# A decoder layer on 8 cores: the embedding projection moved behind the gate's matmul and read from PSUM

## The chip, the cores and the metric

The kernel runs as one program on the 8 cores of one Trainium2 chip. Each core computes 64 of the 256 tokens for one half of the 2048 output columns. The metric is the device time in microseconds of the slowest core.

## The reference

A decoder layer with two attention mixers (NSA and DSA), their merge, an output projection and a per-layer embedding. Only the last two lines bear on the change:

```
h = RMSNorm(x);  proj = h @ w_in            # all projections of both mixers
y = sigmoid(mg_nsa) * (o_nsa @ w_up_nsa) + sigmoid(mg_dsa) * (o_dsa @ w_up_dsa)
x = x + y @ w_out                           # x2 in the kernel
x = x + (p @ w_ple_proj) * sigmoid(RMSNorm(x) @ w_ple_gate)
```

`x` is 256 x 2048 in float32, `p` is 256 x 256, `w_ple_proj` is 256 x 2048, `w_ple_gate` is 2048 x 2048.

## The kernel before

All weights are streamed once from HBM through `ring`, 11 slots of 128 partitions x 2048 float32 (1 MB each). The table `BLOCKS` (line 63) lists the blocks of weights with their number of transfers, in the order in which SP issues them (line 283) and PE uses them. A transfer takes the next slot, whatever its size; transfer c waits until PE has used transfer c - 11, counted by `chunk_used`. Before the end stand `out0` and `out1` (8 transfers of 1 MB each), then `ple` (one of 1 MB: the embedding's weights for the core's 1024 columns), then the gate in two parts: `ga`, the first 384 columns of each half-block, in 8 transfers of 768 KB, and `gb`, the last 128 columns, in 5 transfers (three of 512 KB, two of 256 KB).

A core's 1024 output columns are held as 512 columns on 128 partitions: partitions 0 to 63 hold the 64 tokens for the first 512 columns, partitions 64 to 127 the same tokens for the second 512. The helper `own` (line 861) multiplies one block: for each k-tile of 128 rows two matmuls (line 868), one for each half of the partitions, into one of four PSUM banks `acc`, which are taken in turn. Every matmul in float32 stands in the trace as two records, so 4 matmuls are 8 records.

Around the end of the kernel:

- `out0` and `out1` give `x2`, the residual stream (DVE, line 811), and its sum of squares (line 816). `x2` is transposed by PE in two parts (`x2_turned`) and scaled into `x2T` by DVE (line 822); the k-tiles 0 to 7 of the gate need the first part, 8 to 15 the second.
- The sum of squares is folded by a small matmul (line 1137, in the hook `during_gate`), copied by ACT (line 388) and turned into `half_rstd` by four POOL operations (lines 369 to 375).
- `ple`: PE multiplies `pT` with the embedding's weights, ACT copies the product from PSUM to the tile `ple`, times 0.5 (line 553).
- For `ga` and then `gb`: ACT takes tanh(gate x `half_rstd`) from PSUM into `g_t` (line 558), DVE forms (`g_t` + 1) x `ple` (line 834) and adds `x2` (line 837). This is the sigmoid in its tanh form.
- SP stores both halves of `ga`'s 384 columns and one half of `gb`'s 128 (line 288); ACT's queue stores the other half of `gb`'s (line 561). SP waits for all four, which ends the program.

The order on every engine is that of the code; engines are held together by semaphores written by hand.

Of the kernel before, what the change touches and what calls it, by code (L numbers as in the profile page):

```python
# [21 lines left out]
ALU = mybir.AluOpType  # L22
# [3 lines left out]
P = 128  # L26
# [37 lines left out]
          ("dq", 8), ("dk", 4), ("dz", 8), ("kw", 4), ("mg1", 8), ("mg2", 8), ("mg3", 8),  # L64
          ("un0", 4), ("ud0", 4), ("un1", 4), ("ud1", 4), ("out0", 8), ("out1", 8), ("ple", 1), ("ga", 8), ("gb", 5)]
START, END = {}, {}
# [6 lines left out]

GATES = {"ga": (slice(0, 384), (2,) * 8), "gb": (slice(384, N), (4, 4, 4, 2, 2))}

# [25 lines left out]
def build(nc, x_t, vec_d, p_t, w2_d, w_small, w_common, w_out, w_gate, w_ple, out):  # L101
# [8 lines left out]
    with ctx:  # L110
# [69 lines left out]
        x2T = sb("x2T", [P, KD, OWN])  # L180
        ple = sb("ple", [P, N])
        g_t = sb("g_t", [P, N])
# [72 lines left out]
        def bank_of(name, t=0):  # L255
            return (TURN[name] + t) % NACC
# [4 lines left out]
        for i in range(16):  # L261
            sources[START["out0"] + i] = w_out[i]
        sources[START["ple"]] = w_ple[0]
        at = 0
        for name, (cols, kts) in GATES.items():
            for i, n in enumerate(kts):
                size = n * 2 * (cols.stop - cols.start)
                sources[START[name] + i] = w_gate[:, at:at + size]
                at += size

# [3 lines left out]
        @block.sync  # L274
        def _(sp):
            for c in range(4):
                sp.dma_start(hT[:, 4 * c:4 * c + 4, :], x_t[c].rearrange("p (k t) -> p k t", t=T)).then_inc(x_in[c], 16)
            for c in range(N_CHUNKS):
                if c >= RING:

                    sp.wait_ge(chunk_used, c - RING + 1)
                src = sources[c]
                sp.dma_start(ring[:, c % RING, 0:src.shape[-1]], src).then_inc(landed[c % RING], 16)

            for n, name, half in ((0, "ga", 0), (0, "ga", 1), (1, "gb", 0)):
                cols = GATES[name][0]
                sp.wait_ge(out_ready, n + 1)
                sp.dma_start(out[:, half * N + cols.start:half * N + cols.stop],
                             g_t[half * OWN:(half + 1) * OWN, cols]).then_inc(stored, 16)
            sp.wait_ge(stored, 64)  # L290
# [88 lines left out]
        def _(act):  # L379
# [168 lines left out]
            for pr in range(2):  # L548
                turned(BT, T_Y + pr, yT[:, 8 * pr:8 * pr + 8, :].rearrange("p (h c) t -> p c h t", h=2),
                       aux[BT][:, :].rearrange("p (c h t) -> p c h t", c=4, h=2))  # L550
            b = bank_of("ple")
            act.wait_ge(chunk_used, END["ple"])
            s.activation(ple[:, :], acc[b][:, :], ACT.Copy, scale=0.5).then_inc(acc_out[b], 1)  # L553
            turned(BO, O_SS2, ss2[:, :], aux[BO][:, 0:2])
            act.wait_ge(ss2_step, 4)
            for name, (cols, _) in GATES.items():
                act.wait_ge(chunk_used, END[name])
                s.activation(g_t[:, cols], acc[bank_of(name)][:, 0:cols.stop - cols.start], ACT.Tanh, scale=half_rstd[:, 0:1]).then_inc(g_tanh, 1)
            act.wait_ge(out_ready, 2)
            cols = GATES["gb"][0]  # L560
            act.dma_start(out[:, N + cols.start:N + cols.stop], g_t[OWN:P, cols]).then_inc(stored, 16)
# [3 lines left out]
        def _(dve):  # L565
# [264 lines left out]

            dve.wait_ge(acc_out[bank_of("ple")], TURN["ple"] // NACC + 1)
            for n, (cols, _) in enumerate(GATES.values()):
                dve.wait_ge(g_tanh, n + 1)
                v.scalar_tensor_tensor(out=g_t[:, cols], in0=g_t[:, cols], scalar=1.0, in1=ple[:, cols], op0=ALU.add,
                                       op1=ALU.mult).then_inc(g_step, 1)
                dve.wait_ge(g_step, n + 1)
                v.tensor_tensor(g_t[:, cols], g_t[:, cols], x2[:, 0, cols], ALU.add).then_inc(out_ready, 1)


        @block.tensor  # L840
        def _(pe):
# [6 lines left out]
            def acc_free(name, t=0):  # L848
                turn = TURN[name] + t
                if name == "gb":  # L850

                    pe.wait_ge(x2_ready, 1)
                elif turn >= NACC:
                    pe.wait_ge(acc_out[turn % NACC], turn // NACC)
                return acc[turn % NACC]
# [268 lines left out]
            own("out1", yT, KD, during_out1)  # L1124
            pe.wait_ge(p_in, 16)
            own("ple", pT, 2)
            pe.wait_ge(drained[BT], T_X)

            def during_gate(i):
                if i == 0:  # L1130
                    x2_turned(1)
                if i == 1:
                    pe.wait_ge(drained[BT], T_X + 1)
                if i == 2:
                    pe.wait_ge(x2_ss, 2)
                    bank_free(BO, O_SS2)
                    mm.matmul(aux[BO][:, 0:2], fold2[:, :], ssp[:, :], start=True, stop=True).then_inc(filled[BO], 1)

            for name, hook in (("ga", during_gate), ("gb", None)):
                cols, kts = GATES[name]  # L1140
                own(name, x2T, KD, hook, kts, cols.stop - cols.start)

# [85 lines left out]
```

## Time and profile before

| | |
|---|---|
| median of 3 runs | 448.38 us (448.27 to 450.36) |
| profiled execution, span of the slowest core (core 5) | 453.6 us |
| spans of all cores in it | 451.7 to 453.6 us |
| bytes moved by the core | 147.55 MB, mean 325 GB/s |
| PE busy | 369.7 us (81%) |
| DVE, ACT, POOL busy | 111.2, 87.4, 18.6 us |

The profiled execution's own time is its span; it lies 5.2 us above the median of the runs without a profile. PE, PEld, DVE, ACT and POOL are the five compute rows of the profile (PEld is the weight load of TensorE); SPq and ACTq are the queues from which SP and ACT issue transfers. A row of the timeline begins with its start in us from the span's start and its length; in brackets stands how long the engine was idle before it and who ended that.

### The profile page before, as it was taken

To read this page: it belongs to the slowest core of one execution; us is meant where nothing else is said; L and a number is where in the kernel's file an instruction comes from. 1 tells how busy PE (TensorE), PEld (TensorE's weight loads), DVE (VectorE), ACT (ScalarE), POOL (GpSimd) and SP (SyncE) were. 2 spreads that over 40 slices of the span, in tenths; PEclk is the share of its full clock that TensorE was granted. 3 is DMA by queue.
4 is the path that set the end of the run, shared out by engine and by line. 5 is a ranking of instruction groups with operands and counts; after the bars stand their busy time and mean duration, and the time that the engine had idled before them with its cause. 6 is when DMAs were issued, how large, how long until landed. Compare 5 with 4: busy or idle time off the path is not lost.

```text
span 453.6 us, 4685 instructions; the slowest of 8 cores (451.7 to 453.6 us)
## 1 busy us (share of the span) xinstructions
PE 369.7 (81%) x1965; PEld 188.5 (42%) x1965; DVE 111.2 (25%) x231; ACT 87.4 (19%) x151; POOL 18.6 (4%) x49
## 2 busy tenths in 40 slices
PE   0599995999948998749999999999966676686656
PEld 0594333873306852227736844434411212131223
DVE  3915116290003410034214313233101010010101
ACT  3604024310113121032134112332100000000000
POOL 3001000004000010001010010000000000000010
PEclk9999997999997998988999999999999899999999
DMA  7999999999999999999999999999999999999992
GB/s 207 326 337 335 333 341 332 334 328 334 333 342 337 332 334 332 339 336 337 339 338 333 337 332 339 329 338 334 337 338 337 331 341 331 340 334 332 335 313 95
DMA packets 21941, 147.55 MB, mean 325 GB/s; under 512 B 2592, under 2 KB 2976, under 8 KB 5408
## 3 DMA queue, kind: packets, MB, share of 16 engines
q1 hardware_dynamic: 21408, 146.84, 96.7%
q10 hardware_dynamic: 512, 0.42, 0.4%
q8 instruction: 15, 0.25, 0.2%
q14 instruction: 6, 0.05, 0.0%
HBM read 146.99 MB, written 0.26 MB: 325 GB/s over the span
## 4 chain that ended last, share of the span: by engine, by line
DMA 44%; PE 43%; DVE 4%; issue 4%; ACT 3%; SPq 1%; POOL 0%; DVEq 0%; ACTq 0%
DMA ring<-in_w_common 22%; PE acc L868 14%; PE acc L887 7%; DMA ring<-in_w_out 7%; DMA ring<-in_w_ple 7%; PE acc L889 7%; PE acc L888 7%; DMA ring<-in_w_gate 5%; PE acc L923 3%; DMA ring<-in_w_small 3%; DVE w_lo L704 2%; PE aux_s L1040 1%; ACT prob L525 1%; ACT w_hi L409 1%; PE acc L903 1%
## 5 line engine op out<-in xcount | busy, mean ns | idle before, releaser
L868 PE MATMUL acc<-ring,h_own 128*64 128x512 f32 x576 | 134.1, 607 | 9.4 <-DMA ring<-in_w_common 9.4
L868 PEld LDWEIGHTS acc<-ring,h_own 128*64 128x64 f32 x576 | 38.5, 138 | 84.1 <-issue 72.0
L887 PE MATMUL acc<-w_hi,hT_hi 128*128 128x512 f32 x128 | 53.6, 419 | 16.0 <-DVE w_lo L704 16.0
L704 DVE TENSOR_TENSOR w_lo<-ring,w_hi 128x2048 fp32r<-128x2048 f32 x16 | 36.6, 2292 | 67.4 <-ACT w_hi L409 67.4
L889 PE MATMUL acc<-w_lo,hT_hi 128*128 128x512 f32 x128 | 52.6, 411 | 0.0
L888 PE MATMUL acc<-w_hi,hT_lo 128*128 128x512 f32 x128 | 52.5, 410 | 0.0
L868 PE MATMUL acc<-ring,yT 128*64 128x512 f32 x128 | 31.0, 604 | 15.7 <-DMA ring<-in_w_out 15.5
L868 PE MATMUL acc<-ring,oT 128*64 128x512 f32 x128 | 32.2, 631 | 14.0 <-DMA ring<-in_w_common 14.0
L409 ACT ACTIVATE w_hi<-ring 128x2048 fp32r<-128x2048 f32 x16 | 30.5, 1915 | 67.2 <-PE acc L889 39.4
L887 PEld LDWEIGHTS acc<-w_hi,hT_hi 128*128 128x128 f32 x128 | 25.8, 201 | 25.1 <-issue 19.4
L888 PEld LDWEIGHTS acc<-w_hi,hT_lo 128*128 128x128 f32 x128 | 25.8, 202 | 5.6
L889 PEld LDWEIGHTS acc<-w_lo,hT_hi 128*128 128x128 f32 x128 | 25.6, 200 | 5.9
L923 PE MATMUL acc<-ring,hT 128*128 128x64 f32 x64 | 13.9, 422 | 16.4 <-DMA ring<-in_w_small 16.4
L868 PEld LDWEIGHTS acc<-ring,oT 128*64 128x64 f32 x128 | 8.6, 142 | 36.8 <-DMA ring<-in_w_common 20.8
L868 PEld LDWEIGHTS acc<-ring,yT 128*64 128x64 f32 x128 | 8.0, 136 | 36.0 <-DMA ring<-in_w_out 21.4
L868 PE MATMUL acc<-ring,x2T 128*64 128x384 f32 (+1 forms) x128 | 16.1, 387 | 6.8 <-DMA ring<-in_w_gate 6.6
L923 PEld LDWEIGHTS acc<-ring,hT 128*128 128x128 f32 x64 | 13.7, 332 | 16.4 <-DMA ring<-in_w_small 16.4
L800 DVE SCALAR_TENSOR_TENSOR mg_t<-mg_t,acc 128x512 f32<-128x512 f32 x4 | 2.8, 688 | 46.3 <-PE acc L868 46.3
L868 PEld LDWEIGHTS acc<-ring,x2T 128*64 128x64 f32 x128 | 7.5, 136 | 15.0 <-DMA ring<-in_w_gate 8.6
L388 ACT ACTIVATE yT<-aux_t 128x512 f32<-128x512 f32 x2 | 1.2, 597 | 52.2 <-PE aux_t L912 52.2
L811 DVE TENSOR_SCALAR x<-acc 128x512 f32<-128x512 f32 x2 | 1.4, 692 | 37.9 <-PE acc L868 37.9
L553 ACT ACTIVATE ple<-acc 128x512 f32<-128x512 f32 x1 | 0.6, 597 | 45.3 <-PE acc L868 45.3
(192 smaller groups left out, 246.8 us busy)
## 6 DMA issues: line engine op xcount, KB each, us to landing
ring<-in_w_common SPq DMA_DIRECT2D x112, 1024.0 KB, 24.3
ring<-in_w_out SPq DMA_DIRECT2D x16, 1024.0 KB, 32.1
ring<-in_w_gate SPq DMA_DIRECT2D x8, 768.0 KB, 29.0
hT<-in_x_t SPq DMA_DIRECT2D x4, 512.0 KB, 9.6
ring<-in_w_gate SPq DMA_DIRECT2D x3, 512.0 KB, 23.7
ring<-in_w_ple SPq DMA_DIRECT2D x1, 1024.0 KB, 31.8
ring<-in_w_small SPq DMA_DIRECT2D x1, 832.0 KB, 13.1
ring<-in_w_gate SPq DMA_DIRECT2D x2, 256.0 KB, 19.3
```

The source lines that it names most:

```text
L409: s.activation(w_hi[:, i % HI, :], ring[:, c % RING, :], ACT.Copy).then_inc(w_rounded, 1)
L525: s.activation(prob[:, br, :], prob[:, br, :], ACT.Exp, bias=neg_mx[:, br:br + 1], accum_out=rowsum[:, br + 1 if br < 2 else 3:br + 2 if b ...
L704: v.tensor_tensor(w_lo[:, slot, :], ring[:, slot, :], w_hi[:, i % HI, :].bitcast(F32), ALU.subtract).then_inc(w_split, 1)
L800: v.scalar_tensor_tensor(out=g, in0=g, scalar=1.0, in1=acc[b][:, :], op0=ALU.add, op1=ALU.mult).then_inc(acc_out[b], 1)
L811: v.tensor_scalar(x2[:, pr, :], acc[b][:, :], 0.5, None, ALU.mult).then_inc(x2_ready, 1)
L868: e = mm.matmul(o[half * OWN:(half + 1) * OWN, 0:width], src[:, kt, :], w[:, (2 * k + half) * width:(2 * k + half + 1) * width], start=(kt ...
L887: mm.matmul(o[t][:, :], high, w_hi[:, i % HI, cols], start=(kt == 0), stop=False)
L888: mm.matmul(o[t][:, :], low, w_hi[:, i % HI, cols], start=False, stop=False)
L889: e = mm.matmul(o[t][:, :], high, w_lo[:, slot, cols], start=False, stop=(kt == KD - 1))
L903: e = mm.matmul(o[tile * NBP:(tile + 1) * NBP, 0:HID], xf[:, kv, pos, :], w[:, k * HID:(k + 1) * HID], start=(pos < 4), stop=(pos >= CLEN ...
L923: mm.matmul(o[:, t * ID:(t + 1) * ID], hT[:, kt, t * P:(t + 1) * P], w[:, kt * SMALL:kt * SMALL + ID], start=(kt == 0), stop=(kt == KD - 1))
L1040: e = mm.matmul(aux[b][half * OWN:(half + 1) * OWN, out_cols], stationary[:, half * OWN:(half + 1) * OWN], moving[half], start=starts[0], ...
```

## The change

- `ple` leaves its place between `out1` and the gate. The gate comes directly behind `out1`, undivided: 8 transfers of 1 MB, each contiguous in HBM, into one group of 512 columns.
- The embedding's weights come last, in two transfers: `pa`, 384 columns (768 KB), and `pb`, 128 columns (256 KB). Each is two k-tiles deep, 4 matmuls.
- ACT no longer copies `ple`. It takes one tanh over 512 columns once the gate is done.
- DVE forms `gate_half` = 0.5 x (tanh + 1) over 512 columns, then for `pa` and for `pb`: the product of PSUM and `gate_half`, and the sum with `x2`.
- The hook `during_gate` waits for the second part of `x2T` behind chunk 3 instead of chunk 1.
- The stores stay as they were, with `pa` and `pb` in place of `ga` and `gb`.

```diff
-          ("un0", 4), ("ud0", 4), ("un1", 4), ("ud1", 4), ("out0", 8), ("out1", 8), ("ple", 1), ("ga", 8), ("gb", 5)]
+          ("un0", 4), ("ud0", 4), ("un1", 4), ("ud1", 4), ("out0", 8), ("out1", 8), ("gate", 8), ("pa", 1), ("pb", 1)]
...
-GATES = {"ga": (slice(0, 384), (2,) * 8), "gb": (slice(384, N), (4, 4, 4, 2, 2))}
+PLES = {"pa": slice(0, 384), "pb": slice(384, N)}
...
-            b = bank_of("ple")
-            act.wait_ge(chunk_used, END["ple"])
-            s.activation(ple[:, :], acc[b][:, :], ACT.Copy, scale=0.5).then_inc(acc_out[b], 1)
             turned(BO, O_SS2, ss2[:, :], aux[BO][:, 0:2])
             act.wait_ge(ss2_step, 4)
-            for name, (cols, _) in GATES.items():
-                act.wait_ge(chunk_used, END[name])
-                s.activation(g_t[:, cols], acc[bank_of(name)][:, 0:cols.stop - cols.start], ACT.Tanh, scale=half_rstd[:, 0:1]).then_inc(g_tanh, 1)
+            act.wait_ge(chunk_used, END["gate"])
+            s.activation(g_t[:, :], acc[bank_of("gate")][:, :], ACT.Tanh, scale=half_rstd[:, 0:1]).then_inc(g_tanh, 1)
...
-            dve.wait_ge(acc_out[bank_of("ple")], TURN["ple"] // NACC + 1)
-            for n, (cols, _) in enumerate(GATES.values()):
-                dve.wait_ge(g_tanh, n + 1)
-                v.scalar_tensor_tensor(out=g_t[:, cols], in0=g_t[:, cols], scalar=1.0, in1=ple[:, cols], op0=ALU.add,
-                                       op1=ALU.mult).then_inc(g_step, 1)
+            dve.wait_ge(g_tanh, 1)
+            v.tensor_scalar(gate_half[:, :], g_t[:, :], 1.0, 0.5, ALU.add, ALU.mult).then_inc(g_step, 1)
+            for n, (name, cols) in enumerate(PLES.items()):
+                dve.wait_ge(chunk_used, END[name])
                 dve.wait_ge(g_step, n + 1)
+                v.tensor_tensor(g_t[:, cols], acc[bank_of(name)][:, 0:cols.stop - cols.start], gate_half[:, cols],
+                                ALU.mult).then_inc(g_step, 1)
+                dve.wait_ge(g_step, n + 2)
                 v.tensor_tensor(g_t[:, cols], g_t[:, cols], x2[:, 0, cols], ALU.add).then_inc(out_ready, 1)
...
-            pe.wait_ge(p_in, 16)
-            own("ple", pT, 2)
             pe.wait_ge(drained[BT], T_X)
...
-                if i == 1:
+                if i == 3:
                     pe.wait_ge(drained[BT], T_X + 1)
...
-            for name, hook in (("ga", during_gate), ("gb", None)):
-                cols, kts = GATES[name]
-                own(name, x2T, KD, hook, kts, cols.stop - cols.start)
+            own("gate", x2T, KD, during_gate)
+            pe.wait_ge(p_in, 16)
+            for name, cols in PLES.items():
+                own(name, pT, 2, None, (2,), cols.stop - cols.start)
```

How the instructions stand on three engines (a row: line, operation, output <- inputs, shape, number in a row, and the semaphores waited for).

On PE, behind the last transposes of `y`, before the change:

```order
L868 MATMUL acc<-ring,yT 64x512 x20
L868 MATMUL acc<-ring,pT 64x512 x4
L868 MATMUL acc<-ring,x2T 64x384 x4
L912 MATMUL aux_t<-ident,x 128x128 x4
L868 MATMUL acc<-ring,x2T 64x384 x8
L1137 MATMUL aux_o<-ssp,fold 128x2
L868 MATMUL acc<-ring,x2T 64x384 x20
L868 MATMUL acc<-ring,x2T 64x128 x32
```

and after it:

```order
L866 MATMUL acc<-ring,yT 64x512 x20
L866 MATMUL acc<-ring,x2T 64x512 x4
L910 MATMUL aux_t<-ident,x 128x128 x4
L866 MATMUL acc<-ring,x2T 64x512 x8
L1133 MATMUL aux_o<-ssp,fold 128x2
L866 MATMUL acc<-ring,x2T 64x512 x20
L866 MATMUL acc<-ring,pT 64x384 x4
L866 MATMUL acc<-ring,pT 64x128 x4
```

The 4 matmuls with `pT` have moved from before the gate to the end, as 4 + 4 narrower ones; the gate's 64 narrower ones have become 32 of 512 columns.

On DVE, at the end, before:

```order
L822 TENSOR_TENSOR x2T<-aux_t,vec 128x4x2x64 [waits filled_t]
L834 SCALAR_TENSOR_TENSOR g_t<-g_t,ple 128x384 [waits g_tanh,acc_out2]
L837 TENSOR_TENSOR g_t<-g_t,x 128x384 [waits g_step]
L834 SCALAR_TENSOR_TENSOR g_t<-g_t,ple 128x128 [waits g_tanh]
L837 TENSOR_TENSOR g_t<-g_t,x 128x128 [waits g_step]
```

and after:

```order
L818 TENSOR_TENSOR x2T<-aux_t,vec 128x4x2x64 [waits filled_t]
L828 TENSOR_SCALAR gate_half<-g_t 128x512 [waits g_tanh]
L832 TENSOR_TENSOR g_t<-acc,gate_half 128x384 [waits g_step,chunk_used]
L835 TENSOR_TENSOR g_t<-g_t,x 128x384 [waits g_step]
L832 TENSOR_TENSOR g_t<-acc,gate_half 128x128 [waits g_step,chunk_used]
L835 TENSOR_TENSOR g_t<-g_t,x 128x128 [waits g_step]
```

The last four now wait for matmuls (`chunk_used`), where the 128-column product waited for ACT's tanh; one operation more stands ahead of them.

On SP's queue, the last transfers before:

```order
L283 DMA ring<-in_w_out 128x2048 [waits chunk_used] x16
L283 DMA ring<-in_w_ple 128x2048 [waits chunk_used]
L283 DMA ring<-in_w_gate 128x1536 [waits chunk_used] x8
L283 DMA ring<-in_w_gate 128x1024 [waits chunk_used] x3
L283 DMA ring<-in_w_gate 128x512 [waits chunk_used] x2
L288 DMA out_cols<-g_t 64x384 [waits out_ready] x2
L288 DMA out_cols<-g_t 64x128 [waits out_ready]
```

and after:

```order
L283 DMA ring<-in_w_out 128x2048 [waits chunk_used] x16
L283 DMA ring<-in_w_gate 128x2048 [waits chunk_used] x8
L283 DMA ring<-in_w_ple 128x1536 [waits chunk_used]
L283 DMA ring<-in_w_ple 128x512 [waits chunk_used]
L288 DMA out_cols<-g_t 64x384 [waits out_ready] x2
L288 DMA out_cols<-g_t 64x128 [waits out_ready]
```

The embedding's weights have moved behind the gate's, and there are 10 transfers behind `out1` instead of 14.

## Rows read from the trace of the kernel before

**Rows 1.** The page: span, DMA share and rate in 40 slices, chain by engine.

```profile
span 453.6 us, 4685 instructions; the slowest of 8 cores (451.7 to 453.6 us)
...
DMA  7999999999999999999999999999999999999992
GB/s 207 326 337 335 333 341 332 334 328 334 333 342 337 332 334 332 339 336 337 339 338 333 337 332 339 329 338 334 337 338 337 331 341 331 340 334 332 335 313 95
...
DMA 44%; PE 43%; DVE 4%; issue 4%; ACT 3%; SPq 1%; POOL 0%; DVEq 0%; ACTq 0%
```

**Rows 2.** Busy time by stretch, core 5; the first row names the columns.

```profile
core 5: us, PE busy (x) PEld busy (x) DVE busy (x) ACT busy (x) POOL busy (x), PEclk, DMA share, GB/s
...
380.00:415.00 35.00, 23.32 (x114) 7.25 (x115) 2.08 (x4) 0.60 (x1) 0.00 (x0) 1.00 1.00 335
...
434.00:440.00 6.00, 3.74 (x22) 1.33 (x24) 0.00 (x0) 0.00 (x0) 1.00 (x4) 1.00 0.98 309
446.90:447.80 0.90, 0.87 (x16) 0.85 (x16) 0.87 (x2) 0.00 (x0) 0.00 (x0) 1.00 0.09 34
```

**Rows 3.** SP's last two loads: timeline, and time from issue to landing.

```profile
428.64 0.86 SPq L283 DMA_DIRECT2D ring<-in_w_gate  x1
...
DMA to landing us min/median/max: 20.1/20.1/20.1
...
430.86 0.77 SPq L283 DMA_DIRECT2D ring<-in_w_gate  x1
...
DMA to landing us min/median/max: 18.5/18.5/18.5
```

**Rows 4.** Timeline of the end: start, length, engine, line, operation, [idle before].

```profile
421.22 1.94 PE L868 MATMUL acc<-ring,yT 128*64 128x512 f32 x8 [1.23 <-DMA ring<-in_w_out]
...
423.21 0.69 DVE L811 TENSOR_SCALAR x<-acc 128x512 f32<-128x512 f32 x1 [14.16 <-PE acc L868]
...
426.39 0.60 ACT L553 ACTIVATE ple<-acc 128x512 f32<-128x512 f32 x1 [45.29 <-PE acc L868]
...
444.37 3.65 PE L868 MATMUL acc<-ring,x2T 128*64 128x384 f32 x40 [0.65 <-DMA ring<-in_w_gate]
...
445.99 0.58 ACT L558 ACTIVATE g_t<-acc,half_rstd 128x384 f32<-128x384 f32 x1 [12.22 <-PE acc L868]
...
447.27 0.56 DVE L837 TENSOR_TENSOR g_t<-g_t,x 128x384 f32<-128x384 f32 x1
...
448.18 1.97 PE L868 MATMUL acc<-ring,x2T 128*64 128x128 f32 x32 [0.15 <-DMA ring<-in_w_gate]
450.19 0.37 ACT L558 ACTIVATE g_t<-acc,half_rstd 128x128 f32<-128x128 f32 x1 [3.62 <-PE acc L868]
450.59 0.29 DVE L834 SCALAR_TENSOR_TENSOR g_t<-g_t,ple 128x128 f32<-128x128 f32 x1 [2.77 <-ACT g_t L558]
450.92 0.29 DVE L837 TENSOR_TENSOR g_t<-g_t,x 128x128 f32<-128x128 f32 x1
451.24 0.54 ACTq L561 DMA_DIRECT2D out_cols<-g_t  x1
```

**Rows 5.** The stores: KB and us to landing; lengths of SP's three issues (ns).

```profile
out_cols<-g_t SPq DMA_DIRECT2D x2, 96.0 KB, 2.2
...
out_cols<-g_t SPq DMA_DIRECT2D x1, 32.0 KB, 1.8
out_cols<-g_t ACTq DMA_DIRECT2D x1, 32.0 KB, 2.0
...
L288 SPq DMA_DIRECT2D out_cols<-g_t x3: 467/549/571, 447.9 to 451.2; - x3
```

**Rows 6.** DVE operations by line: ns min/median/max, first and last start.

```profile
L800 DVE SCALAR_TENSOR_TENSOR mg_t<-mg_t,acc x4: 686/688/689, 335.7 to 373.7; 128x512 f32<-128x512 f32 x4
...
L804 DVE TENSOR_TENSOR y<-mg_t x2: 691/692/692, 349.2 to 374.5; 128x512 f32<-128x512 f32 x2
...
L583 DVE TENSOR_SCALAR x_own<-hT,vec x4: 346/348/353, 7.3 to 17.8; 128x256 f32<-128x256 f32 x4
```

More of the change, by code:

```diff
@@ L180, in build @@
         x2T = sb("x2T", [P, KD, OWN])
-        ple = sb("ple", [P, N])
+        gate_half = sb("gate_half", [P, N])
         g_t = sb("g_t", [P, N])
@@ L262, in build @@
             sources[START["out0"] + i] = w_out[i]
-        sources[START["ple"]] = w_ple[0]
+        for i in range(8):
+            sources[START["gate"] + i] = w_gate[i]
         at = 0
[L265 to L269, printed above, removed]
+        for name, cols in PLES.items():
+            size = 4 * (cols.stop - cols.start)
+            sources[START[name]] = w_ple[:, at:at + size]
+            at += size
         block = ctx.enter_context(nc.Block())
@@ L283, in _ @@
                 sp.dma_start(ring[:, c % RING, 0:src.shape[-1]], src).then_inc(landed[c % RING], 16)
-            for n, name, half in ((0, "ga", 0), (0, "ga", 1), (1, "gb", 0)):
-                cols = GATES[name][0]
+            for n, name, half in ((0, "pa", 0), (0, "pa", 1), (1, "pb", 0)):
+                cols = PLES[name]
                 sp.wait_ge(out_ready, n + 1)
@@ L550, in _ @@
                        aux[BT][:, :].rearrange("p (c h t) -> p c h t", c=4, h=2))
-            b = bank_of("ple")
-            act.wait_ge(chunk_used, END["ple"])
-            s.activation(ple[:, :], acc[b][:, :], ACT.Copy, scale=0.5).then_inc(acc_out[b], 1)
             turned(BO, O_SS2, ss2[:, :], aux[BO][:, 0:2])
             act.wait_ge(ss2_step, 4)
-            for name, (cols, _) in GATES.items():
-                act.wait_ge(chunk_used, END[name])
-                s.activation(g_t[:, cols], acc[bank_of(name)][:, 0:cols.stop - cols.start], ACT.Tanh, scale=half_rstd[:, 0:1]).then_inc(g_tanh, 1)
+            act.wait_ge(chunk_used, END["gate"])
+            s.activation(g_t[:, :], acc[bank_of("gate")][:, :], ACT.Tanh, scale=half_rstd[:, 0:1]).then_inc(g_tanh, 1)
             act.wait_ge(out_ready, 2)
-            cols = GATES["gb"][0]
+            cols = PLES["pb"]
             act.dma_start(out[:, N + cols.start:N + cols.stop], g_t[OWN:P, cols]).then_inc(stored, 16)
@@ L849, in acc_free @@
                 turn = TURN[name] + t
-                if name == "gb":
+                if name == "pb":
                     pe.wait_ge(x2_ready, 1)
@@ L1137, in during_gate @@
                     mm.matmul(aux[BO][:, 0:2], fold2[:, :], ssp[:, :], start=True, stop=True).then_inc(filled[BO], 1)
-            for name, hook in (("ga", during_gate), ("gb", None)):
-                cols, kts = GATES[name]
-                own(name, x2T, KD, hook, kts, cols.stop - cols.start)
+            own("gate", x2T, KD, during_gate)
+            pe.wait_ge(p_in, 16)
+            for name, cols in PLES.items():
+                own(name, pT, 2, None, (2,), cols.stop - cols.start)
 CORES = 8
@@ L1161, in compress, with ple_blocks @@
         return np.asarray(w[0]).reshape(4, 8, P, HID).transpose(0, 2, 1, 3).reshape(4, P, CHUNK)
-    def gate_blocks(w):
-        w = w.reshape(KD, P, 2, N).transpose(1, 0, 2, 3)
-        return np.concatenate([w[..., cols].reshape(P, -1) for cols, _ in GATES.values()], axis=1)
+    def ple_blocks(w):
+        w = w.reshape(2, P, 2, N).transpose(1, 0, 2, 3)
+        return np.concatenate([w[..., cols].reshape(P, -1) for cols in PLES.values()], axis=1)
     shared = {"c1": compress(cmp_w1_k), "c2": compress(cmp_w1_v)}
@@ L1197 @@
             "w_out": np.ascontiguousarray(np.concatenate([_chunks(wo[:, own], 2), _chunks(wo[:, other], 2)], axis=0)),
-            "w_gate": gate_blocks(np.concatenate([wg[own, own], wg[other, own]], axis=0)),
-            "w_ple": np.ascontiguousarray(_chunks(wp[:, own], 2)),
+            "w_gate": np.ascontiguousarray(_chunks(np.concatenate([wg[own, own], wg[other, own]], axis=0), 2)),
+            "w_ple": ple_blocks(wp[:, own]),
         })
```

## The prediction

> **What bounds the kernel now.** I read the page first, from the span to the DMA slices to the chain of waits. The DMA engines are at nine tenths or more in 38 of 40 slices, and the data comes at about 335 GB/s throughout; DMA also has the largest share of the chain [rows 1]. So the kernel streams its weights, and everything ahead of the last bytes is paid for by the stream. The change moves the same bytes: behind `out1` come 1 MB of `ple` and 8 MB of gate, before and after. What can change is the rate of those 9 MB and what follows the last of them.
>
> Next, the stretches near the end [rows 2]. From 380 to 415 us the DMA share is 1.00 at 335 GB/s; from 434 to 440 it is 0.98 at 309 GB/s; at 446.9 to 447.8 the share is only 0.09, little more than one engine of sixteen (0.0625). The stream does not stop for all engines at once: the last one alone brings the ends of the last transfers. The granted clock is 1.00 in all three, TensorE's upper level.
>
> When the last bytes land follows from the issues [rows 3]: the last gate transfer but one (256 KB) is issued at 428.64 and lands 20.1 us later, at 448.7; the last is issued at 430.86 and lands 18.5 us later, at 449.4. I call 449.4 L. Two transfers of 256 KB lie 0.7 us apart here.
>
> Then the timeline behind L [rows 4]. PE is in its last row of matmuls (448.18 + 1.97 = 450.15, 0.75 after L), ACT takes the tanh of 128 columns at 450.19, DVE does two operations at 450.59 and 450.92, ending at 451.21, and the last output is issued at 451.24. Outputs land 2.2 us after the issue for 96 KB, and 1.8 (SP) and 2.0 us (ACT) for 32 KB [rows 5]: 451.24 + 2.0 = 453.2, and the span ends 0.4 later, at 453.6. L to end is 4.2 us. The first 384 columns were finished early (DVE until 447.27 + 0.56 = 447.83), and nothing of theirs lies on this path.
>
> **The change, part by part.**
>
> *Early `ple` removed.* Its matmuls and ACT's 0.60 us copy at 426.39 [rows 4] lay under the stream; taking them out gives nothing at the end. The gate's first matmuls now follow `out1` directly; they need only the first half of `x2T`, which has been there since before `out1` ended. The second half is needed at gate chunk 4 instead of chunk 2, so the moved wait gets looser. The chain to `half_rstd` (fold matmul, ACT, four POOL operations) stays at chunk 2 and has four further chunks as cover. SP has 10 transfers behind `out1` instead of 14, all issued earlier, since the ring counts transfers and not bytes. Cost of all this: zero, covered by the stream, and no wait on PE, ACT, POOL or SP comes last there.
>
> *The rate of the last 9 MB.* Gate rows of 6, 4 and 2 KB from a matrix with a row pitch of 64 KB become contiguous 1 MB blocks, the form in which `w_out` came. Bounds: at best a gain of what 309 against 335 GB/s costs over the 6 us of that stretch [rows 2], 6 x 26/335 = 0.47 us; at worst a loss of the same 8% on the 1 MB of `ple`, which now comes in rows of 6 and 2 KB, 0.25 us. Part of the 309 may be engines that have run dry already, so I take half of the gain: **-0.25 us**. The Trainium skill (DMA: Bandwidth & Descriptors, section "Latency and other measured facts") reports that HBM copies slow down at row pitches of large powers of two, 207 GB/s at 512 KB. No run here has that pitch; at 64 KB the rows show at most the 8% just used, so by the rows the rule is weak here. What it would give if it held more strongly is a rival below.
>
> *The matmuls at the end.* Bytes and order of engines being equal, `pb` (256 KB) lands at L, `pa` (768 KB) at L - 0.7 = 448.7. The last gate chunk lands three such steps ahead of `pa`, 3 x 0.7 = 2.1 us, at 446.6; its 512-column group takes 1.99 us from start to reader (421.22 to DVE at 423.21) [rows 4], so it ends at 448.6, just as `pa` lands. `pa` is 4 matmuls of 384 columns, the same as one old gate chunk, and those took 1.62 us from the first matmul to the reader (444.37 to ACT at 445.99) [rows 4]: **450.4**, counting 0.05 for waking up. `pb` is 4 matmuls of 128 columns: 32 records took 1.97 us [rows 4], so 8 take 0.5 and `pb` is done by 450.9, inside DVE's work on `pa`. Before, PE was done at 450.15.
>
> *ACT and the gate's half.* The tanh leaves the tail (0.37 us plus 0.04 for the hand-over [rows 4]). It now covers 512 columns (0.60, as the copy of 512 columns took [rows 4]) from 448.65, and `gate_half` on DVE follows: at most 0.69 us, as for 512 columns from PSUM or with two inputs, at least the 0.35 us that a TENSOR_SCALAR of 256 columns takes [rows 6]. That ends at 449.7 to 450.0, before `pa` is ready at 450.4. Its cover is `pa`'s matmuls; without them it would add up to 1.3 us.
>
> *DVE at the end.* This is where the price is. Before, two operations of 128 columns stood behind the tanh (0.29 + 0.04 + 0.29). Now four operations stand behind `pa`: 384 columns twice (0.56 each [rows 4]) and 128 twice (0.29), with gaps of 0.04 for DVE's own semaphore. That the product reads PSUM costs nothing: 512 columns with a PSUM input took 688 ns, and 692 from SBUF alone [rows 6]. From 450.4: `pa` is ready to store at 450.4 + 0.56 + 0.04 + 0.56 = 451.56, `pb` at 451.56 + 0.04 + 0.29 + 0.04 + 0.29 = 452.2. Before it was 451.21: **+1.0 us**.
>
> *The stores.* SP's three output transfers now come together. One issue holds SP's queue for 0.55 or 0.57 us [rows 5]. `pa`'s two start at 451.6 and 452.15; the second lands at 452.15 + 2.2 = 454.35. `pb`'s half on SP waits behind both and is issued at 452.7, landing at 452.7 + 1.8 = **454.5**; ACT's half, issued at 452.25, lands at 454.25. Before, the last landed at 453.2: **+1.3 us**, of which 0.3 is SP's queue.
>
> Sum: +1.3 - 0.25 = **+1.05 us**. The profiled execution takes 453.6 us by its span, 5.2 us over the median of the runs, 448.38. I know no part of this path that differs between the two, so the difference is put on the median: 448.38 + 1.05 = 449.4.
>
> **The rivals.**
>
> *B, `pa` is out of the way in time.* If `pa` lands early enough to be finished on DVE when `pb` lands, only 0.5 of matmul and two 128-column operations remain: L + 0.03 + 0.55 + 0.04 + 0.29 + 0.04 + 0.29 = L + 1.25, against L + 1.8 before: -0.55, with the rate -0.8, so **447.6**. It needs `pa` to land some 2.3 us ahead of `pb` (0.05 + 1.62 of matmuls + 0.04 + 1.16 of DVE, less the 0.58 that `pb`'s matmuls take behind L). For it: transfers do land at different paces on the engines. Against: 0.7 us per 256 KB [rows 3].
>
> *C, the pitch.* If the 64 KB pitch holds back all 8 MB of the gate at the 8% of [rows 2], contiguous blocks bring L forward by up to 8 MB / 335 GB/s x 8% = 2.0 us: 448.38 + 1.3 - 2.0 = **447.7**. The Trainium skill's rule on row pitches, named above, would point this way. Against it: most of the gate came through in slices of about 335 GB/s [rows 1], and 309 is seen only where engines begin to run dry.
>
> *D, the other side: the last engine loses its sprint.* The last 384-column chunk landed at 444.37, where PE took it up [rows 4], so the 2 MB behind it came in 5.0 us on the engine that ended last; at 335 GB/s 2 MB take 6.3. That engine was nearly alone then [rows 2]. If other engines still stream beside it up to L, L moves by up to 1.2 us, on top of the +1.3: **450.9**, slower by 0.56%. It decides once the DMA share still stands above one half at some 2 us before L. Against it: the bytes per engine are the same, and nothing in the change holds the other engines longer.
>
> *E, the change doesn't take the gate off the tail.* If gate chunk 7 lands late, tanh and `gate_half` (1.3 us) come last instead of `pa`. The margin is 0.4 to 0.7 us; beyond it, each 0.1 costs 0.1, but a late chunk 7 delays `pa`'s matmuls on PE as well. This gives 449.6 to 450.0 and lies in the forecast's range.
>
> **How the numbers follow.** Forecast with E 0.68 (449.0 to 450.2), B 0.08, C 0.08, D 0.12, rest 0.04. The range from 447.5 to 451.0 takes in the forecast, the bounds of the rate, and B, C and D at their prices; it leaves out their far ends and the rest. A difference within 0.5% (2.2 us) is about what a measurement of this kernel can't tell from none: 446.1 to 450.6 counts as the same. Faster by more: only B and C together, 0.05. Slower by more: D and a part of the rest, 0.15. Same: 0.80.
>
> **What would show it.** In the profile of the changed kernel: DVE's four operations follow each other without a wait after `pa`'s matmuls and end about 1 us later after L than before; SP's third output starts some 0.5 us after DVE's last operation and lands last; tanh and `gate_half` end before the 384-column product starts. The forecast is wrong if DVE waits for `pb`'s matmuls (B), if the stretch before the last 5 us shows clearly over 320 GB/s and L comes over 0.5 us earlier (C), if the DMA share stays high up to L (D), or if the product waits for `gate_half` (E).

## The result, and the profile after

The changed kernel took 452.12 us (median of 20 runs, 450.9 to 453.64). The kernel before, run 20 times beside it, took 449.61 (448.27 to 453.36). The ratio is 1.0051 [1.0037, 1.0065]: slower by 2.3 us (1.7 to 2.9). The forecast was +1.05 us and "same", so the sign came out and less than half of the size; the ratio lies at the bound of 0.5% between the two answers, with its interval on both sides. The figures 449.4 and 451.0 hung on a median of three runs of before, which lay 1.2 us under that of twenty; against 449.61 the upper end would be 452.2.

The page of the changed kernel, with the same lines as [rows 1]:

```profile
span 451.2 us, 4569 instructions; the slowest of 8 cores (448.8 to 451.2 us)
...
DMA  7999999999999999999999999999999999999981
GB/s 209 344 340 338 344 333 349 330 333 349 332 338 336 347 339 338 342 336 332 346 338 344 338 343 344 333 325 343 328 344 339 340 343 336 320 345 337 339 296 50
...
PE 53%; DMA 34%; DVE 5%; issue 4%; ACT 3%; POOL 0%; SPq 0%; DVEq 0%; ACTq 0%
```

The last slice (11.3 us) went from 95 to 50 GB/s: the data ends earlier within the span, and a longer stretch without data follows it. The span itself, 451.2 against 453.6, is that of one execution each, and the ratio of the timed runs goes the other way; so I compare the parts of the end, not the spans.

Busy time by stretch, core 7; the first row names the columns. The last two stretches stand as far before the last landing as those of [rows 2] did:

```profile
core 7: us, PE busy (x) PEld busy (x) DVE busy (x) ACT busy (x) POOL busy (x), PEclk, DMA share, GB/s
...
380.00:415.00 35.00, 22.77 (x108) 6.93 (x108) 2.08 (x4) 0.00 (x0) 0.00 (x0) 1.00 1.00 335
...
429.50:435.50 6.00, 3.71 (x18) 1.18 (x18) 0.00 (x0) 0.17 (x1) 1.15 (x4) 1.00 1.00 332
...
442.30:443.20 0.90, 0.77 (x4) 0.34 (x6) 0.00 (x0) 0.00 (x0) 0.00 (x0) 1.00 0.08 34
```

In the steady stretch the rate is 335 GB/s as before. The 6 us stretch shows 332 GB/s where it showed 309, but 309 was the lowest of the eight cores: between 434 and 440 us they showed 309 to 324. One engine of sixteen still brings the last bytes (0.08), as it did (0.09).

SP's last load and its landing, then the timeline of the end, with the columns of [rows 4]:

```profile
417.44 1.07 SPq L283 DMA_DIRECT2D ring<-in_w_ple  x1
...
DMA to landing us min/median/max: 27.4/27.4/27.4
```

```profile
442.43 1.94 PE L866 MATMUL acc<-ring,x2T 128*64 128x512 f32 x8 [0.57 <-DMA ring<-in_w_gate]
444.37 1.95 PE L866 MATMUL acc<-ring,pT 128*64 128x384 f32 x16
444.47 0.69 ACT L554 ACTIVATE g_t<-acc,half_rstd 128x512 f32<-128x512 f32 x1 [14.55 <-PE acc L866]
445.19 0.43 DVE L828 TENSOR_SCALAR gate_half<-g_t 128x512 f32<-128x512 f32 x1 [20.35 <-ACT g_t L554]
445.92 0.56 DVE L832 TENSOR_TENSOR g_t<-acc,gate_half 128x384 f32<-128x384 f32 x1 [0.30 <-PE acc L866]
446.52 0.56 DVE L835 TENSOR_TENSOR g_t<-g_t,x 128x384 f32<-128x384 f32 x1
446.99 0.28 DVE L832 TENSOR_TENSOR g_t<-acc,gate_half 128x128 f32<-128x128 f32 x1
447.10 1.88 SPq L288 DMA_DIRECT2D out_cols<-g_t  x3
447.31 0.29 DVE L835 TENSOR_TENSOR g_t<-g_t,x 128x128 f32<-128x128 f32 x1
447.63 0.56 ACTq L557 DMA_DIRECT2D out_cols<-g_t  x1
```

The last load lands at 417.44 + 27.4 = 444.86; that is L here. PE goes from the gate into `pa` without a pause, the tanh and `gate_half` run beside it, DVE waits 0.30 us for `pa` and then does its four operations in a row. It ends at 447.60, which is L + 2.74 (L + 2.69 to 2.75 on the eight cores); before it was L + 1.81 (451.21 - 449.4). Then come the stores. Lengths of SP's issues, and KB and us to landing, on core 7:

```profile
L288 SPq DMA_DIRECT2D out_cols<-g_t x3: 548/572/668, 447.1 to 448.3; - x3
...
out_cols<-g_t SPq DMA_DIRECT2D x2, 96.0 KB, 2.2
...
out_cols<-g_t ACTq DMA_DIRECT2D x1, 32.0 KB, 1.9
out_cols<-g_t SPq DMA_DIRECT2D x1, 32.0 KB, 2.5
```

SP's third issue starts 1.2 us after its first and lands 2.5 us later, at 450.8; before, 32 KB took SP 1.8 [rows 5]. On core 0 of the same execution it takes twice as long as before. The page counts the packets of queue q14, of the kind "instruction", by themselves:

```profile
q14 instruction: 6, 0.05, 0.1%
...
out_cols<-g_t SPq DMA_DIRECT2D x1, 32.0 KB, 3.7
```

From the last landing to the end of the span, as a mean over the 8 cores, it took 4.24 us before (4.19 to 4.29) and 7.02 after (6.31 to 7.55). I call this the tail. It has grown by 2.78 us, where +1.3 was predicted. The chain on DVE explains 0.93 of it. Why does a store of 32 KB take 2.5 to 3.7 us? The transfers' records of the same execution name something that the prediction had not thought of, a packet of 8 KB on q14, an instruction fetch. Each of the four stores lands in sixteen parts:

```
after, us: fetch on q14 (length), then the landing of the 63rd and of the 64th of SP's and ACT's 64 store parts
core 0: 448.39 (1.94)   449.18  450.75
core 1: 448.27 (1.97)   449.03  450.72
core 2: 446.27 (1.69)   447.07  448.38
core 7: 449.55 (0.53)   450.30  450.78
before, core 5: 447.03 (0.42)   453.19  453.23
```

Before, the fetch had ended before the first store was issued, and the last two parts landed within 0.05 us of each other. After, it falls among the stores on every core, and the last part comes alone, 0.4 to 1.7 us behind the 63rd.

### The profile page after: what moved, and what is told of

It reads as the page before. It is cut to its first block, busy times and chain, and to the rows that moved or that the text cites. A ratio compares the mean times of both kernels' runs of the same rounds, so it can differ in the third digit from the quotient of the medians.

```text
span 451.2 us, 4569 instructions; the slowest of 8 cores (448.8 to 451.2 us)
## 1 busy us (share of the span) xinstructions
PE 383.5 (85%) x1909; PEld 192.5 (43%) x1909; DVE 111.5 (25%) x232; ACT 86.6 (19%) x149; POOL 18.6 (4%) x49
## 4 chain that ended last, share of the span: by engine, by line
PE 53%; DMA 34%; DVE 5%; issue 4%; ACT 3%; POOL 0%; SPq 0%; DVEq 0%; ACTq 0%
PE acc L866 22%; DMA ring<-in_w_out 14%; DMA ring<-in_w_common 11%; PE acc L885 7%; PE acc L887 7%; PE acc L886 7%; DMA ring<-in_w_gate 7%; PE acc L921 3%; DMA hT<-in_x_t 2%; PE acc L901 1%; ACT prob L525 1%; PE aux_s L1038 1%; DVE w_lo L700 1%; ACT w_hi L409 1%; PE acc L928 1%
## 5 line engine op out<-in xcount | busy, mean ns | idle before, releaser
L866 PE MATMUL acc<-ring,h_own 128*64 128x512 f32 x576 | 144.6, 652 | 0.0
L866 PEld LDWEIGHTS acc<-ring,h_own 128*64 128x64 f32 x576 | 41.4, 146 | 81.2 <-issue 81.2
L885 PE MATMUL acc<-w_hi,hT_hi 128*128 128x512 f32 x128 | 54.9, 429 | 6.6 <-DVE w_lo L700 6.6
L887 PE MATMUL acc<-w_lo,hT_hi 128*128 128x512 f32 x128 | 54.2, 423 | 0.0
L886 PE MATMUL acc<-w_hi,hT_lo 128*128 128x512 f32 x128 | 53.9, 421 | 0.0
L866 PE MATMUL acc<-ring,oT 128*64 128x512 f32 x128 | 30.7, 602 | 15.9 <-DMA ring<-in_w_common 15.9
L886 PEld LDWEIGHTS acc<-w_hi,hT_lo 128*128 128x128 f32 x128 | 26.9, 210 | 5.6
L887 PEld LDWEIGHTS acc<-w_lo,hT_hi 128*128 128x128 f32 x128 | 26.7, 209 | 5.8
L866 PE MATMUL acc<-ring,x2T 128*64 128x512 f32 x64 | 15.5, 604 | 7.3 <-DMA ring<-in_w_gate 7.3
L866 PEld LDWEIGHTS acc<-ring,x2T 128*64 128x64 f32 x64 | 4.1, 136 | 17.3 <-DMA ring<-in_w_gate 9.5
## 6 DMA issues: line engine op xcount, KB each, us to landing
ring<-in_w_ple SPq DMA_DIRECT2D x1, 256.0 KB, 27.4
```

The lines of the kernel that those rows point to most:

```text
L866: e = mm.matmul(o[half * OWN:(half + 1) * OWN, 0:width], src[:, kt, :], w[:, (2 * k + half) * width:(2 * k + half + 1) * width], start=(kt ...
L885: mm.matmul(o[t][:, :], high, w_hi[:, i % HI, cols], start=(kt == 0), stop=False)
L886: mm.matmul(o[t][:, :], low, w_hi[:, i % HI, cols], start=False, stop=False)
L887: e = mm.matmul(o[t][:, :], high, w_lo[:, slot, cols], start=False, stop=(kt == KD - 1))
```

## The experiments

All ratios are to the kernel before on the same chip, with a 95% interval. "Span" is the mean over cores and runs less that of before, ± two standard errors. "Tail" is as above, a mean over the 8 cores of the profiled execution; in the kernel before it is 4.24.

**The changed kernel again, as the yardstick of two chips.**

> The changed kernel once more, as the yardstick for the three beside it. In the profiled execution the time from the last load's landing to the end of a core was 6.3 to 7.6 us, before 4.2 to 4.3. Theory F (fetch): about 1 us of it is the matmuls and DVE operations behind the last bytes, 0.4 SP's queue of stores, and 0.4 to 1.7 us a last store of which one part in sixteen lands late, because an 8 KB packet of the instruction queue q14 runs on the same DMA engine just then. Rival S (serial tail only): the tail is what the prediction said, and the rest of the difference is in the stream ahead of the last bytes. Both: 2 to 3 us slower than before; SP's last store lands 3 us or more after its issue on most cores.

> The changed kernel as yardstick for the next ones, and the partner of pad_act_b. All theories: 1.8 to 2.3 us over before by the mean over cores and runs; last load to end 6.2 to 7.7 us in the profile, with SP's last store landing up to 4 us after its issue.

Measured: 1.0040 [1.0016, 1.0064], span +2.08 ± 0.50, tail 6.78; and 1.0064 [1.0040, 1.0088], span +2.19 ± 0.44, tail 7.05. The rows of the stores of the first, its slowest core:

```profile
out_cols<-g_t SPq DMA_DIRECT2D x2, 96.0 KB, 2.2
...
out_cols<-g_t ACTq DMA_DIRECT2D x1, 32.0 KB, 1.9
out_cols<-g_t SPq DMA_DIRECT2D x1, 32.0 KB, 3.9
```

The records of that core show the order:

```
after_again, core 5: fetch on q14, 8192 B: 453.98 to 455.86; SP's last store, 64 packets of 512 B: 60 of them ended by 454.09,
the last 4 run from 455.85 to 455.95
```

Four small packets, one engine's share of the store, come directly behind the fetch. The records do not name the engine of a packet; that the four waited on the engine that carried the fetch is inferred from the times. On all 40 cores of the five executions in which the fetch met the stores, the last four packets start within 4 ns of its end.

**Move the fetch: four more instructions on ACT.** The change takes instructions out of ACT's stream (149 where there were 151). If that is what shifts the fetch, padding ACT's stream shifts it again.

```diff
+            for n in range(4):
+                s.activation(pad[:, n:n + 1], vec[:, n:n + 1], ACT.Copy)
             for pr in range(2):
                 turned(BT, T_Y + pr, ...
```

> The changed kernel with 4 one-column copies more on ACT (into a tile that nobody reads), placed while ACT idles behind the last attention head, so that ACT's instruction stream is 4 longer ahead of the end. F: the fetch falls on ACT crossing a fixed place in its stream; it moves forward by some ten or more us, the late part of the last store goes, SP's last store lands after 2 us as before, and the time falls by 1.0 to 1.6 us against the changed kernel, to about 1 us over before (ratio about 1.002). S, or a fetch that belongs to SP: no change against the changed kernel (within 0.3 us), and the last store stays late.

> The same kernel as pad_act, a second set of runs. In the first set the profile showed the tail 0.9 us shorter than the changed kernel's, mean of 8 cores (6.78 to 5.90), and the mean of the cores' spans over all runs fell by 0.45 +- 0.6 us, which does not tell 0.9 from nothing. F (the fetch costs what the tail shows): mean span 0.6 to 1.1 us under after_c. S (something else takes it back): within 0.3 us of after_c.

Measured: the fetch went to 318 to 326 us, into the stream. Rows of the stores, slowest core of the first:

```profile
out_cols<-g_t SPq DMA_DIRECT2D x2, 96.0 KB, 2.2
...
out_cols<-g_t ACTq DMA_DIRECT2D x1, 32.0 KB, 1.9
out_cols<-g_t SPq DMA_DIRECT2D x1, 32.0 KB, 2.0
```

SP's last store is back at 2.0 us and the tail falls from 6.78 and 7.05 to 5.90 in both. The times say less: 1.0034 [1.0014, 1.0054] and 1.0054 [1.0033, 1.0075]; against the yardsticks the spans differ by -0.45 ± 0.6 and 0.0 ± 0.8. So the tail was shown, and the gain in time not yet.

**The same cause in the kernel before.** Here two activations of ACT became one, so that ACT's stream is shorter by two, as in the change; the rest is the kernel before, but that PE's wait for these copies counts two fewer.

```diff
             for t in range(TT):
-                for d in range(2):
-                    s.activation(ik2[:, t, d, :], acc[b][...], ACT.Copy, ...)
+                s.activation(ik2[:, t, :, :], acc[b][...].unsqueeze(1).to_broadcast([P, 2, ID]), ACT.Copy, ...)
```

> The kernel before with 2 instructions fewer on ACT, far from the end (the four small copies into ik2 are made by two with a broadcast input), so that ACT's stream has the length of the changed kernel's. F: the fetch that came at 447.0, while nothing was being stored, now comes with the last stores; SP's or ACT's last store lands 0.4 to 1.7 us later than before, and the time rises by about 0.5 to 1.5 us (ratio 1.001 to 1.0035) with nothing else changed. S: no change, ratio within 0.001 of 1.

Measured: 0.9983 [0.9961, 1.0005], span -0.30 ± 0.46, tail 4.34. F's rise of 0.5 to 1.5 us did not come. The fetch did move with ACT's instructions, from 444.4 to 447.0 us on the several cores to 451.0 to 453.4, but in this kernel that is behind the stores' packets, and SP's last store took 1.8 us as before. So F was not tested here as it was meant to be. Where these runs show a fetch that delays something, it meets the stores, and two instructions are not enough to say where it lands.

**The queue of three stores: one of `pa`'s to ACT.**

```diff
-            for n, name, half in ((0, "pa", 0), (0, "pa", 1), (1, "pb", 0)):
+            for n, name, half in ((0, "pa", 0), (1, "pb", 0)):
...
-            act.wait_ge(out_ready, 2)
-            cols = PLES["pb"]
-            act.dma_start(out[:, N + cols.start:N + cols.stop], g_t[OWN:P, cols]).then_inc(stored, 16)
+            for n, cols in enumerate(PLES.values()):
+                act.wait_ge(out_ready, n + 1)
+                act.dma_start(out[:, N + cols.start:N + cols.stop], g_t[OWN:P, cols]).then_inc(stored, 16)
```

(with the four instructions on ACT as well)

> As pad_act, and the second store of the 384 columns is moved from SP's queue to ACT's, so that each queue issues two stores instead of three and one. If SP's queue is worth the 0.3 to 0.5 us of the prediction, this is 0.3 to 0.5 us faster than pad_act; if the stores of one queue overlap, the same as pad_act. Both F and S expect that gain; under S it is counted from the changed kernel itself (about 2 us over before), under F from pad_act (about 0.6 us over before).

Measured: 1.0017 [0.9998, 1.0036], span +0.88 ± 0.35, tail 5.61. Two issues on each queue take 0.3 us off the tail against three on SP, and 0.75 ± 0.5 off the span of `pad_act`, on one chip. It was the best that the edits to the stores gave, and still not faster than before.

**The chain on DVE: parts of 256 and 256 columns** instead of 384 and 128, with the two edits above.

```diff
-PLES = {"pa": slice(0, 384), "pb": slice(384, N)}
+PLES = {"pa": slice(0, 256), "pb": slice(256, N)}
```

> As pad_split, with the embedding's weights in two transfers of 256 columns (512 KB each) instead of 384 and 128. If DVE's chain behind the first product sets the end, as the prediction has it: the first product is ready 0.4 us earlier after the last load, its two operations take 0.43 us each instead of 0.56, the second's 0.43 instead of 0.29; DVE ends some 2.25 us after the last load instead of 2.74, and the stores no longer queue: tail 0.3 to 0.5 us shorter than pad_split's 5.6, mean span 0.3 to 0.6 us over before. If PE alone sets it (the second product now waits for 512 KB and 0.4 us more of matmuls): no gain or a loss of 0.3 us.

Measured: 1.0030 [1.0013, 1.0046], span +1.10 ± 0.48, tail 5.31 (5.06 to 5.21 on seven cores, 6.52 on core 0). The end of core 1, and the landings of its two last loads:

```profile
446.02 1.90 PE L869 MATMUL acc<-ring,pT 128*64 128x256 f32 x16
446.30 0.69 ACT L557 ACTIVATE g_t<-acc,half_rstd 128x512 f32<-128x512 f32 x1 [15.08 <-PE acc L869]
447.02 0.43 DVE L831 TENSOR_SCALAR gate_half<-g_t 128x512 f32<-128x512 f32 x1 [21.18 <-ACT g_t L557]
447.55 0.42 DVE L835 TENSOR_TENSOR g_t<-acc,gate_half 128x256 f32<-128x256 f32 x1
...
448.80 0.43 DVE L838 TENSOR_TENSOR g_t<-g_t,x 128x256 f32<-128x256 f32 x1
```

```profile
415.46 4.29 SPq L284 DMA_DIRECT2D ring<-in_w_ple  x2
...
DMA to landing us min/median/max: 28.3/29.1/30.0
```

The last load is issued by 418.4 and lands 28.3 us later, at 446.7, so DVE's end at 449.23 is L + 2.5, where the changed kernel had L + 2.74. With fewer columns `pa` is ready before `gate_half`: DVE goes from `gate_half` into the product without a wait (447.45 to 447.55), and the tanh and `gate_half` have come onto the path. On the seven cores the tail is 0.5 shorter than that of `pad_split`; the other half of it lies in the stores, now of one size (64 KB, 2.0 on SP and 2.2 us on ACT). The spans of this kernel and of `pad_split`, from different chips, can't be told apart; against `pad_act_b`, on one chip, this edit and the moved store together give -1.10 ± 0.8 us.

Core 0 is the exception because PE came late there. Its stretch in the last matmuls of the gate, with the columns of [rows 2]:

```profile
444.00:446.00 2.00, 2.00 (x8) 0.69 (x6) 0.00 (x0) 0.00 (x0) 0.00 (x0) 0.50 0.14 55
```

The granted clock is 0.50, the lower level of 1.2 GHz, from 440.6 to 447.4 us; between 438 and 440 PE had been busy for 0.78 us of two. DVE ended at L + 3.87. On one core of `after_c` the same cost 0.7 us: PE was busy for 0.02 us between 442 and 444, the clock was at the lower level from 444.4 to 447.8, and DVE ended at L + 3.45. What makes it fall on these cores and not on the others was not tried.

**The row pitch of the stream.** The prediction's rate term took rows at a pitch of 64 KB, as the gate has before, to be slower than contiguous blocks. These kernels lay the kernel before's other weights, in rows of 8 KB, out at that pitch, all loads and bytes the same; the gate's rows of 6, 4 and 2 KB stay as they were. `pitch_all` does it for the common weights, `pitch_more` for `w_out` too, `pitch_128k` with 16 chunks to a row.

```diff
-            sources[1 + c] = w_common[c]
+            sources[1 + c] = w_common[c // 8][:, c % 8 * CHUNK:(c % 8 + 1) * CHUNK]
```

> The kernel before, with the 112 common transfers (112 MB) read from rows of 8 KB at a pitch of 64 KB, where they were contiguous; same bytes, same instructions. This is the layout that the gate had before, on 14 times the bytes. If the pitch costs the 8% that 309 against 335 GB/s would be, the kernel is some 27 us slower; half of that, as the forecast's term of -0.25 us for 8 MB has it (1% of 25 us), 3 to 4 us slower. If the pitch costs nothing, within 1 us of before.

> As pitch_all, and the 16 transfers of w_out at the same 64 KB pitch too, so that the whole stream up to the embedding and the gate has one layout. pitch_all was 0.5% faster (ratio 0.9951 [0.9932, 0.997]), against all that had been expected; in its profile the last DMA engine ended 2.0 us behind the median one, before 5.2. Theory L (layout evens out the engines): the effect is there again, ratio 0.993 to 0.997, and the last engine stays within 2.5 us of the median. Rival N (a chance of that set of runs): ratio within 0.002 of 1. If the pitch acts by the MB, w_out adds 16/112 of 2.2 us, 0.3 us, which can't be told apart here.

> As pitch_more with a pitch of 128 KB (16 transfers side by side). L: as fast as pitch_more or somewhat faster (ratio 0.991 to 0.997). If a wider pitch makes the rows of a transfer fall together in memory, it is slower than pitch_more, and slower than before if this outweighs the evening out.

Measured: 0.9951 [0.9932, 0.9970], 0.9951 [0.9935, 0.9968] and 0.9956 [0.9941, 0.9970]; spans -1.52 ± 0.41, -1.82 ± 0.31 and -1.60 ± 0.26. For rows of 8 KB the pitch makes the kernel faster, the other way than the term's reason. Busy time by stretch of `pitch_more`, core 7; the second stretch stands 2.5 to 1.6 us ahead of the last landing, as 446.9 to 447.8 did before:

```profile
core 7: us, PE busy (x) PEld busy (x) DVE busy (x) ACT busy (x) POOL busy (x), PEclk, DMA share, GB/s
...
100.00:400.00 300.00, 255.31 (x1350) 124.19 (x1350) 60.20 (x120) 56.23 (x104) 11.13 (x19) 0.97 1.00 336
...
444.70:445.60 0.90, 0.90 (x16) 0.84 (x16) 0.87 (x2) 0.00 (x0) 0.00 (x0) 1.00 0.34 127
```

The steady rate is 336 GB/s, the same as before. What differs is the end: the DMA share is 0.34 where [rows 2] had 0.09, as several engines finish together. The last of the sixteen engines lands 5.2 us behind the median one before (mean of the cores), and 2.05, 2.8 and 1.95 us behind it in these three. It holds for all kernels here: 3.5 to 6.0 in ten executions with contiguous blocks, 2.0 to 2.8 in six with the pitch. The tail stays as it was (4.41, 4.23, 4.22). That the evener end is what gives the 1.5 to 1.8 us of span fits these numbers; it was not tried apart from the layout. The Trainium skill (DMA: Bandwidth & Descriptors, section "Latency and other measured facts") has HBM copies run at 207 GB/s at a pitch of 512 KB and at 164 at 2 MB. No run here has such a pitch; at 64 and 128 KB the ratios above show no slowdown.

**The number of transfers.** The change has 10 transfers behind `out1` where there were 14. To price one, every load of the kernel before was cut in two halves of its columns: 143 more transfers, with rows of 4 KB instead of 8.

```diff
-                sp.dma_start(ring[:, c % RING, 0:src.shape[-1]], src).then_inc(landed[c % RING], 16)
+                w = src.shape[-1] // 2
+                for at in (0, w):
+                    sp.dma_start(ring[:, c % RING, at:at + w], src[:, at:at + w]).then_inc(landed[c % RING], 16)
...
-                pe.wait_ge(landed[c % RING], 16 * (c // RING + 1))
+                pe.wait_ge(landed[c % RING], 32 * (c // RING + 1))
```

> The kernel before with every load issued as two transfers of half the columns (286 for 143; rows of 4 KB for 8 KB in the common weights, the same bytes). It makes large what the change does in little: 10 transfers behind out1 for 14, rows of 8 KB for 6, 4 and 2. If transfers and row size cost nothing, within 1 us of before. If the forecast's -0.25 us for 8 MB is due to them and acts by the MB, 4 us slower or more. The tail is the same but for the last transfer's rows (1 KB for 2 KB).

Measured: 1.0354 [1.0329, 1.0379], 472.98 against 456.37 us. Busy time of the same 300 us, first of the kernel before (core 5), then of this one (core 0):

```profile
100.00:400.00 300.00, 255.50 (x1340) 123.41 (x1340) 60.18 (x120) 56.27 (x104) 11.13 (x19) 0.97 1.00 336
```

```profile
100.00:400.00 300.00, 256.28 (x1332) 127.83 (x1330) 66.36 (x140) 56.24 (x104) 11.13 (x19) 0.96 1.00 324
```

The DMA engines are as busy (1.00) and bring 324 GB/s instead of 336. 16.6 us over 143 transfers are 0.12 us for each one more; by this price four fewer would give 0.5 us. Whether it is the transfer or its shorter rows that costs this was not separated.

**The change's price on an even stream.** The last runs put the changed kernel on weights at 64 KB pitch, the gate's too, without the four instructions on ACT and with them.

```diff
+            sources[START["gate"] + i] = w_gate[:, i * CHUNK:(i + 1) * CHUNK]
```

(beside `pitch_more`'s edits)

> The changed kernel with every large weight, its gate too, at the 64 KB pitch. It tells whether the price of the change hangs on the uneven end of the stream. If the tail is a fixed price: pitch_more plus 2.0 to 2.8 us, ratio about 0.9995 to 1.001. If the price came from one late DMA engine: less, pitch_more plus 0 to 1 us.

> The changed kernel with the 64 KB pitch once more, as partner of the next. All theories: as changed_pitch, 0.3 to 0.9 us over before by the mean of cores, ratio about 1.0007; tail 6.3 to 7.4 us on every core.

> changed_pitch with the 4 small copies of pad_act on ACT. F (the fetch costs what the tail shows): the fetch moves to some 320 us, the tail falls from 6.7 to 5.9 us and the mean span falls by 0.5 to 1.1 us against changed_pitch_b. S (it costs nothing, or something else takes it back): mean span within 0.25 us of changed_pitch_b.

Measured: `changed_pitch` 1.0007 [0.9993, 1.0021], tail 6.68; `changed_pitch_b` 1.0006 [0.9985, 1.0027], tail 7.07; `changed_pitch_pad` 0.9997 [0.9982, 1.0012], tail 5.98. SP's last store, slowest core of `changed_pitch_b` and of `changed_pitch_pad`:

```profile
out_cols<-g_t SPq DMA_DIRECT2D x1, 32.0 KB, 3.8
```

```profile
out_cols<-g_t SPq DMA_DIRECT2D x1, 32.0 KB, 2.1
```

Two things follow. `changed_pitch` less `pitch_more`, on one chip, is +2.39 ± 0.3 us of span with 2.45 us of tail: the change costs its tail, on an uneven stream as on an even one. And `changed_pitch_pad` less `changed_pitch_b`, on one chip, is -0.57 ± 0.29 us of span: moving the fetch out of the stores does save time, about half of the 1.09 us that the tail shows. Weighted over the three pairs with and without the fetch it is -0.5 ± 0.25. Why the other half isn't in the time is open; each tail is from one execution, the span from many.

**A version faster than both kernels** is `pitch_more`: the kernel before with its weights at 64 KB pitch, 0.9951 [0.9935, 0.9968], 453.72 against 456.37 us.

## Why the prediction was right or wrong

*What bounds it*: right. The stream's steady rate is the same in both kernels, and what the change costs, it costs behind L. Nothing of the gate's earlier start, nor of `ple` taken out, shows at the end.

*The chain on DVE, +1.0*: right. It measured +0.93 (DVE's end from L + 1.81 to L + 2.74). The parts agree to some 0.1 us: `pa`'s product starts 1.55 behind PE's first matmul of `pa` (1.62 said), the four DVE operations take 1.68 (445.92 to 447.60; 1.82 said), and `gate_half` is done at 445.62, 0.30 ahead of the product. Its cover was thin, 0.30 where 0.4 to 0.7 was said: `halves` took it away, and `gate_half` came onto the path.

*The stores, +0.3*: this is the step that failed. "`pb`'s half on SP waits behind both ... landing at 452.7 + 1.8" counted the queue and gave the store its old length. Without a fetch in the way the tail is 5.90, so that the stores cost 5.90 - 4.24 - 0.93 = 0.73 us: the third issue starts 1.2 instead of 1.1 us after the first, and the store takes 2.0 to 2.1 us instead of 1.8, which with the 0.3 makes 0.6 to 0.7. And the fetch adds 7.02 - 5.90 = 1.12 us to the tail. The sum is 0.93 + 0.73 + 1.12 = 2.78, where 1.3 was said. So the step put the stores at 0.3, and they cost 1.85 by the tail: the forecast gave the fetch nothing and the queue too little. That the fetch delays the store is shown by the records and by the tails of three pairs of kernels with and without it. In time it is worth 0.5 ± 0.25 and not 1.12; with that the sum is 0.93 + 0.73 + 0.5 = 2.2, beside the measured 2.3. What decides the moment of a fetch is open.

*The rate, -0.25*: neither shown nor excluded. The timed +2.3 less the tail's +2.78 leaves -0.5 ± 0.6 for the stream; with the fetch at its worth in time nothing is left. The bound came from 309 GB/s on the slowest of eight cores. At the same distance from each core's last landing the transfers' records give, as means over the cores, 322 GB/s before and 337 in the profile above, but 328 and 339 in two more executions of the changed kernel and 328 in `before_act_minus2`, so the difference is within what one kernel's executions differ by. The pitch as a reason did not hold for rows of 8 KB. The four transfers fewer would give -0.5 at 0.12 us each, but on the even stream, where the change has them too, time and tail agree (2.39 and 2.45). That they matter was not tried by itself. If the term comes out near its size, it is by luck.

*The rivals.* B, `pa` out of the way: no, PE does `pa` and `pb` back to back and DVE never waits for `pb`. C, the pitch: no. The stretch that was to show over 320 GB/s did, with 332, but -0.5 ± 0.6 for the stream leaves no room for its 2.0 us, and the pitch by itself made the stream no slower. D, the last engine loses its sprint: no, 0.08 of DMA share 2 us ahead of L; what came out slower was the tail and not L. E, the gate last: not in this execution, `gate_half` was done 0.30 us before the product; on one core of `after_c`, with TensorE at its lower level, a late gate cost 0.7 us.

## What to carry to other kernels

Price the end of a kernel from the last landing to the span's end, on every core, which in the kernel before was the same on all eight within 0.1 us while the spans differed by 1.9. A step taken off the tail buys nothing if what takes its place is wider: here a tanh of 128 columns left, and two DVE operations on 384 columns and two more stores in SP's queue came. And an edit to one engine's instruction count can move that engine's instruction fetch onto the last stores; look where the instruction queues' transfers fall before an output's length is put into a sum.

## What the runs showed of the hardware

- An instruction fetch of 8 KB can hold a small store, it seems by sharing a DMA engine with it: 1.88 us of fetch, then the four 512 B packets, 1.9 us behind the other 60. The Trainium skill (Runtime: NRT & Kernel Launch, section "Instruction fetch mechanics") says that an engine's sequencer fetches over a DMA queue of its own while it executes, at a cost mostly hidden; q14 in the trace agrees with the first, and the -0.57 ± 0.29 us that moving one fetch gave is a case where it wasn't hidden.
- The layout of weights in memory changes how evenly the sixteen engines finish: 3.5 to 6.0 us from the median engine's last landing to the last one's with contiguous 1 MB blocks, 2.0 to 2.8 at a pitch of 64 or 128 KB, at 336 GB/s in the steady part of both `before` and `pitch_more`.
- Transfers of half the size with half the row length brought 324 instead of 336 GB/s at full engines, +3.5% of the kernel's time.
- `gate_half`, a TENSOR_SCALAR of 512 columns from and to SBUF, took 0.43 us, between the bounds 0.35 and 0.69; the tanh of 512 columns 0.69, where a copy took 0.60 [rows 4].
